# Arguments of the scan's decays made on ScalarE by relus instead of on VectorE

### What does this kernel compute?

```python
def segsum(a):
    t = a.shape[-1]
    cs = jnp.cumsum(a, axis=-1)
    seg = cs[..., :, None] - cs[..., None, :]
    mask = jnp.tril(jnp.ones((t, t), dtype=bool))
    return jnp.where(mask, seg, -jnp.inf)

def ssd_scan(xs, a, bm, cm):
    ...
    decay = jnp.exp(segsum(a_c))
    cb = jnp.einsum("bclgn,bcsgn->bgcls", cm_c, bm_c)
    y_diag = jnp.einsum("bgcls,bgrcls,bcsgrp->bclgrp", cb, decay, xs_c)
    ...
```

### What does the change do?

The scan's two tensor_scalars per head on VectorE are taken out. ScalarE copies the sums a second time, with their own sign, and makes max(cs[s] - cs[l], 0) by two activations with the function Relu, scale -1 and the column of sums as bias. It waits for them and takes exp of the negative. The waits for the row, for the copied sums and for the buffer go with them to ScalarE.

```diff
-        small = sb("small", [P, 80 + 4 * SH])
+        small = sb("small", [P, 80 + 6 * SH])
...
+        pcs = small[:, 80 + 4 * SH:80 + 6 * SH]
...
                 act(ncs, banks[7][:, 0, 0:2 * SH], ACT.Copy, scale=-1.0).then_inc(*up("ac_steps", "ncs copied", l))
+                act(pcs, banks[7][:, 0, 0:2 * SH], ACT.Copy).then_inc(*up("ac_steps", "pcs copied", l))
...
             def scan(l):
                 for h in range(SH + 4):
                     if h < SH:
-                        f = decays[h % 5]
-                        q.wait_ge(*at("decay args", l, h))
-                        act(f[:, 0:384], f[:, 0:384], ACT.Exp).then_inc(*up("ac_scan", "decays", l, h))
+                        f, row = decays[h % 5], step_rows[h // 2 % 4][:, h % 2, :]
+                        q.wait_ge(*at("step rows landed", l, h // 2))
+                        q.wait_ge(*at("pcs copied", l))
+                        if h > 4:
+                            q.wait_ge(*at("y made", l, h - 5))
+                        act(f[:, 0:S], row, ACT.Relu, bias=pcs[:, h:h + 1], scale=-1.0).then_inc(
+                            *up("ac_scan", "decay fall", l, h, 0))
+                        act(f[:, S:S + P], row[:, P:S], ACT.Relu, bias=pcs[:, SH + h:SH + h + 1], scale=-1.0).then_inc(
+                            *up("ac_scan", "decay fall", l, h, 1))
+                        q.wait_ge(*at("decay fall", l, h, 1))
+                        act(f[:, 0:384], f[:, 0:384], ACT.Exp, scale=-1.0).then_inc(*up("ac_scan", "decays", l, h))
                         if h % 2 and h // 2 + 4 < SH // 2:
                             ask_rows(l, h // 2 + 4)
                     yield
...
             def scan(l):
                 for h in range(SH + 4):
-                    if h < SH:
-                        f, row = decays[h % 5], step_rows[h // 2 % 4][:, h % 2, :]
-                        q.wait_ge(*at("step rows landed", l, h // 2))
-                        q.wait_ge(*at("ncs copied", l))
-                        if h > 4:
-                            q.wait_ge(*at("y made", l, h - 5))
-                        ts("ve_scan", ("decay args", l, h), f[:, 0:S], row, ncs[:, h:h + 1], 0.0, ALU.add, ALU.min)
-                        ts("ve_scan", ("decay args", l, h), f[:, S:S + P], row[:, P:S], ncs[:, SH + h:SH + h + 1], 0.0,
-                           ALU.add, ALU.min)
                     if h >= 4 and h % 2:
```

### What does the profiler show before the change?

How to read it: one execution, slowest core, us unless ns; L and a number is a source line. 1 busy time by engine, 2 the same in 40 slices (tenths; PEclk the granted TensorE clock), 3 DMA queues, 4 the chain that set the end, 5 groups by cost and what they waited for, 6 DMA issues and landing times.

```text
span 2513.7 us, 33602 instructions
## 1 busy us (share of the span) xinstructions
PE 2331.4 (93%) x12952; PEld 1946.8 (77%) x12952; DVE 1849.0 (74%) x2733; ACT 1313.3 (52%) x2087; POOL 979.3 (39%) x632
## 2 busy tenths in 40 slices
PE   6998999999998989999999889999999988899999
PEld 5777777887777767787787767799878877677997
DVE  4676858974677769986976676599579676756993
ACT  5355464445455464445555555467455555555763
POOL 1242345641332435642533364234334334542342
PEclk9999999999999999999999999999999999999999
DMA  6344549984344449984453434546644435444554
GB/s 189 89 121 134 159 151 312 329 277 120 93 130 134 147 151 323 309 271 143 137 147 103 136 125 150 176 143 187 191 146 148 118 110 147 130 159 143 177 180 138
DMA packets 265246, 419.33 MB, mean 167 GB/s; under 512 B 13248, under 2 KB 136448, under 8 KB 264960
## 3 DMA queue, kind: packets, MB, share of 16 engines
q1 hardware_dynamic: 245952, 355.78, 45.4%
q0 software_dynamic: 14432, 52.96, 6.2%
q10 hardware_dynamic: 4704, 8.46, 1.1%
HBM read 416.03 MB, written 1.11 MB: 166 GB/s over the span
## 4 chain that ended last, share of the span: by engine, by line
DVE 39%; PE 39%; ACT 12%; issue 7%; POOL 1%; DMA 1%; DVEq 0%; SPq 0%; ACTq 0%; POOLq 0%
PE bank L631 38%; DVE w_lo L1745 8%; DVE arena L1771 8%; ACT w_hi L1166 4%; DVE prob L1771 3%; DVE probT L1771 3%; DVE tmp L1763 2%; DVE tmp L1771 2%; DVE prob L1768 2%; DVE arena L1763 2%; ACT L1168 1%; DVE probT L1768 1%; ACT prob L1169 1%; ACT arena L1168 1%; POOL w_lo L2537 1%
## 5 line engine op out<-in xcount | busy, mean ns | idle before, releaser
L631 PE MATMUL bank<-w_hi,arena_r 128*128 128x512 f32 (+1 forms) x3584 | 1153.2, 395 | 61.7 <-DVE w_lo L1745 24.8
L2537 POOL TENSOR_TENSOR w_lo<-raw,w_hi 128x1024 fp32r<-128x1024 f32 (+1 forms) x240 | 598.9, 2495 | 912.2 <-ACT w_hi L1166 911.4
L1166 ACT ACTIVATE w_hi<-raw 128x1024 fp32r<-128x1024 f32 x672 | 696.8, 1050 | 485.1 <-PE bank L631 467.1
L1745 DVE TENSOR_TENSOR w_lo<-raw,w_hi 128x1024 fp32r<-128x1024 f32 (+1 forms) x432 | 632.7, 1474 | 399.1 <-ACT w_hi L1166 390.7
L631 PEld LDWEIGHTS bank<-w_hi,arena_r 128*128 128x128 f32 x3584 | 675.8, 190 | 231.4 <-DVE w_lo L1745 41.9
L631 PE MATMUL bank<-w_lo,arena_r 128*128 128x512 f32 (+1 forms) x1792 | 697.0, 389 | 0.0
L631 PE MATMUL bank<-arena_r,w_hi 128*128 128x256 f32 x3648 | 683.7, 289 | 6.2 <-DVE arena_r L1771 3.1
L631 PEld LDWEIGHTS bank<-arena_r,w_hi 128*128 128x128 f32 x3648 | 579.2, 195 | 28.9 <-issue 25.0
L631 PE MATMUL bank<-arena_r,w_lo 128*128 128x256 f32 x1824 | 520.8, 286 | 0.0
L631 PEld LDWEIGHTS bank<-w_lo,arena_r 128*128 128x128 f32 x1792 | 340.7, 190 | 63.9 <-issue 0.5
L631 PEld LDWEIGHTS bank<-arena_r,w_lo 128*128 128x128 f32 x1824 | 355.0, 195 | 0.0
(11 more groups left out here) (198 smaller groups left out, 2294.0 us busy)
## 6 DMA issues: line engine op xcount, KB each, us to landing
raw<-in_w_in SPq DMA_DIRECT2D x284, 512.0 KB, 3.7
raw<-in_w_up SPq DMA_DIRECT2D x132, 512.0 KB, 4.6
arena<-in_w_ada POOLq DMA_DIRECT2D x96, 512.0 KB, 6.1
raw<-in_w_down SPq DMA_DIRECT2D x88, 512.0 KB, 4.7
raw<-in_w_gate SPq DMA_DIRECT2D x44, 512.0 KB, 5.7
raw<-in_w_out SPq DMA_DIRECT2D x32, 512.0 KB, 4.4
raw<-in_w_so SPq DMA_DIRECT2D x32, 512.0 KB, 4.2
raw<-in_w_ro SPq DMA_DIRECT2D x16, 512.0 KB, 4.7
```

The source lines that it names most:

```text
L631: return e.matmul(out, lhsT, rhs, start=start, stop=stop, skip_group_check=skip)
L1166: return e.activation(out, in_, func, scale=scale)
L1745: e.tensor_tensor(w_lo[u % SPLIT][:, 0:n * width], raw[u % RAW][:, 0:n * width], h.bitcast(F32), ALU.subtract).then_inc(*up("lo_by_vector" ...
L2537: e.tensor_tensor(w_lo[u % SPLIT][:, 0:n * width], raw[u % RAW][:, 0:n * width], h.bitcast(F32), ALU.subtract).then_inc(*up("lo_by_gpsimd" ...
```

### What were the times without the change?

| | before |
|---|---|
| time, median of 3 (lowest, highest) | 2504.01 us (2500.49, 2521.64) |
| profiled execution: its own time / span of the trace | 2515.89 / 2513.7 us |
| TensorE (PE) busy | 2331.4 us, 93% |
| VectorE (DVE) busy | 1849.0 us, 74% |
| ScalarE (ACT) busy | 1313.3 us, 52% |
| GpSimd (POOL) busy | 979.3 us, 39% |
| chain that ended last | DVE 39%, PE 39%, ACT 12%, issue 7% |
| mean granted clock of TensorE | 0.982 |
| w_hi split on ScalarE, 672 of 128x1024 | 1050 ns each |
| w_lo on VectorE, 432 | 1474 ns each |
| w_lo on GpSimd, 240 | 2495 ns each |

### Faster or slower?

Faster: a run takes 1.0% less time than it did.

| | before | after |
|---|---|---|
| time, median of 4 (lowest, highest) | 2509.9 us (2500.49, 2521.64) | 2480.53 us (2476.35, 2483.45) |
| ratio, 95% interval | | 0.9898 [0.9873, 0.9923] |
| profiled execution: its own time / span of the trace | 2515.89 / 2513.7 us | 2476.35 / 2474.2 us |
| TensorE busy | 2331.4 us | 2316.5 us |
| VectorE busy | 1849.0 us | 1761.4 us |

What follows compares the result with a forecast made beforehand. VectorE was taken to limit each scan, with TensorE's waiting capping the gain at 21 us. Scans of 56 to 58 us in place of 62 give about 10 us: 2504 - 10 = 2494 us, range 2483 to 2508.

Steps and rivals of the forecast that it cites:

- VectorE is the limit of the scan: Within each scan VectorE takes 60% of the chain of waits from 1425 to 1490 us with the decay arguments alone.
- four tensor_scalars that took 0.92 us in one place and 5.25 us in another: The same four decay-argument instructions on VectorE in the scan, taking 0.92 or 5.25 us with GpSimd at work beside them.
- 21 us are the most that the change can give: TensorE is busy 51.4 of 62 us in both scans; its waiting, some 10.5 us each, caps the gain.
- a head costs ScalarE 1.2 us: In the scan, relu, relu, wait and exp take an estimated 1.2 us per head, 38 us for 32 heads.
- ScalarE gets about as full as TensorE: With w_hi splits and copies added to the heads, ScalarE has about 50 to 53 us per scan, just under TensorE.
- a scan takes 56 to 58 us in place of 62: Each scan shortens from 62 to 56 to 58 us; two scans give about 10 us.
- the other side: ScalarE needs 1.35 us or more per head, w_hi comes late: scan 66 us, kernel 2512; slower by over 1% 0.06.
- a table load between every relu and exp: On ScalarE in the scan, a table load between relu and exp would cost far more than late splits; held unlikely.

### Why was the prediction right in its direction and too small in its size?

Forecast were 2494 us, 10 us less than before, in a range of 2483 to 2508, with a chance of 0.87 that the change stays within 1%. The kernel took 2480.5 us, below that range, and gained 25.6 us, 1.02% with an interval of 0.8 to 1.3%.

The main cause of the gain is that the scan's decay arguments no longer wait for GpSimd. As tensor_scalars on VectorE they took 0.27 to 0.35 us alone and up to 2.41 us when they began beside a GpSimd instruction, and behind them the whole scan waited. With the arguments left on VectorE and only their form changed, so that one operand lay in PSUM, none took over 0.482 us, and the two scans got 17.0 us shorter; the change itself made them 23.7 us shorter. Behind the start of each scan the two kernels are about equal (41.5 and 39.5 us against 42.2 and 40.8, where the kernel before needed 51.4 and 48.9). The other part of the gain, 3.3 and 3.1 us, lies in the first heads: ScalarE makes their relus while VectorE still copies x, which the matmuls need. With the first relu held back until those copies were done, it was lost (the scans got 3.9 and 4.6 us longer, with a table load of 1.28 us that the delay puts in the way, and in the second a stretch of TensorE at a lower clock).

Point by point:

- That VectorE is the limit of the scan, by its 60% of the chain and by four tensor_scalars that took 0.92 us in one place and 5.25 us in another: right, and the run with one operand in PSUM shows that how much GpSimd stretches them, and not the number or the order of the instructions, was the cost. The prediction named GpSimd beside them and gave that no price.
- That 21 us are the most that the change can give, because TensorE was busy 51.4 of 62 us in each scan: this step failed. The time that TensorE needs is not its busy time in a disturbed scan. Over the same matmuls of the first scan it was busy 58.3 us before, 53.8 us after and 51.4 us with GpSimd's multiplies left out of the kernel before. The single matmuls are as long in all three (their durations add up to 110.9, 110.8 and 110.4 us), but where TensorE is held up they overlap less, so that more of the time shows as busy. What could be gained was not 10.5 us a scan but 69.6 - 51.7 = 17.9 us in the first and 17.1 us in the second, 35 us in all. The Trainium skill, "Perfetto Trace Analysis", section "Identifying the Most-Contended Engine", says that matmul busy time is a poor measure of how near TensorE is to its limit; the three busy times for the same matmuls agree.
- That a head costs ScalarE 1.2 us: it measured 1.25 us from relu to relu. That ScalarE gets about as full as TensorE: right, it was busy 54.8 of 57.1 us, and it is the new limit: with GpSimd's multiplies left out as well, the scans got only 1.1 and 1.3 us shorter.
- That a scan takes 56 to 58 us in place of 62, and the two give 10 us: this is the term that was mis-sized. The 62 us are a window that holds most of a scan. The same matmuls took 51.1 us in the changed kernel's first scan and 51.3 us in its second, so they gained 10.9 and 10.6 us and not 4 to 6. ScalarE's work had been put at 50 to 53 us, and it was busy 49.9 and 50.3 us of these, which is right. What failed is the 5 us or so that the sum left above the work of TensorE, put at 51.4 us, and of ScalarE: the stretch was only 1.2 and 1.0 us longer than ScalarE's busy time, and TensorE's busy time itself had come down to 47.8 and 48.1 us. Another 1.6 and 0.6 us came from the edges of the scans, which the window left out. Over a whole scan, with the edges, the lengths are 57.1 and 56.0 us (69.6 and 67.3 before); that these look like the forecast is chance, as they are of more matmuls.
- The sum had nothing for the earlier start of the first heads, which is 3.3 and 3.1 us of the gain.
- That the other side, w_hi splits that come late behind a head's three instructions, makes a scan 66 us: this did not happen. ScalarE kept up, with 1.25 us per head and 11 splits of 1.05 us.
- That a table load between every relu and exp is unlikely: right. There was one load of 1.28 us per scan, between the first pair of relus and its exp, and none between later ones.

Of the 25.6 us measured, 23.7 us are thus found in the scans. The remainder is well inside the interval of 19 to 32 us. The two profiled executions are 39.5 us apart, but 15.4 us of that lie ahead of the first scan, where kernels with the same code there differed by 12.7 and 15.2 us between themselves.

What stays open: how much of the 17.9 us that the kernel before gains in its first scan without GpSimd's multiply is contention and how much the shorter way from ScalarE to TensorE. 14.3 us of it lie behind the start, where the arguments with one operand in PSUM alone gave 9.9 us; the rest was not taken apart.

### What carries over to other kernels?

Look at the shortest and the longest duration of one form, not at its mean: 0.27 and 2.4 us for the same tensor_scalar suggests that it waits inside, and comparing its end with the end of GpSimd's instruction says for whom. There are then two ways out, another engine or another form of the instruction, and the form alone, with one operand in PSUM, gave about the same rate here. Measure a stretch between two instructions that both kernels have, and forecast it between the same two; take the floor of TensorE from a place where it runs without a break, not from its busy time where it is held up.

### What did the runs show of the hardware?

- A scalar_tensor_tensor of 128x256 with one tensor in SBUF and one in PSUM took 0.470 us and one of 128x128 0.337 us, beside GpSimd work or not; the tensor_scalar with SBUF alone took 0.35 and 0.28 us undisturbed. So 128 more columns cost 0.13 us in the form that GpSimd did not disturb and 0.07 us in the one that it did.
- For these tensor_scalars it counted which of the two began first. Each of the 54 that began within a GpSimd instruction took 0.71 to 2.41 us. Another 24 were under way when a GpSimd instruction began; they took 0.35 us or less.
- Other instructions are disturbed as well: VectorE's w_lo of 128x1024, with two operands in SBUF, took 1.23 us undisturbed. Around the two scans of the changed kernel 11 of them took 1.46 to 3.39 us; each began within a GpSimd instruction and ended 1.08 to 1.09 us after it.
- In the kernel with the PSUM operand TensorE's granted clock fell to 0.85 over 10 us after a stretch of 5 us in which it had worked for 1.80 us; at the second scan it stayed at 1.00. In the one with the late relu it fell in the second scan, to 0.50 (1.2 GHz) over 5 us, after a stretch in which TensorE had worked 1.75 of 5 us.
